# Width-31 depthwise convolution as a two-phase filter on even and odd tokens

### What does this kernel compute?

```python
h = _rmsnorm(x, norm_g[l]) * (1.0 + scale[:, None, :]) + shift[:, None, :]
proj = jnp.einsum("bsd,de->bse", h, w_in[l])
a_b, a_c, a_x, a_z, b_v, b_g, b_z = jnp.split(proj, SPLITS, axis=-1)
y_a = a_b * _causal_depthwise_conv(a_c * a_x, conv_a_w[l]) * jax.nn.silu(a_z)   # width 3
u = b_v * jax.nn.sigmoid(b_g)
u = _causal_depthwise_conv(u, conv_b_w[l]) + conv_b_b[l]                        # width 31
y_b = jax.nn.silu(_layernorm(u, ln_b_g[l], ln_b_b[l])) * jax.nn.silu(b_z)
y = jnp.concatenate([y_a, y_b], axis=-1)
x = x + gate[:, None, :] * jnp.einsum("bse,ed->bsd", y, w_out[l])
# final _rmsnorm(x, final_g); D_MODEL 4096, each mixer 2048 channels, all f32
```

### What does the change do?

With x0 the even-indexed and x1 the odd-indexed inputs of a half and g_j the sum of the two taps 2j and 2j+1, the convolution's two output phases are formed from three shorter filters: x1 with the even taps (16 instructions), x0 with the odd taps (15, 513 wide), and x0 + x1 with the tap sums (16). Four more instructions combine them: 51 instructions of about 512 tokens for 62. The result goes back into `ub`, where `acc` held it before. Each half's tokens are laid out as even ones first, then odd ones, throughout: the host permutes x and the output, the halo is permuted, the tile `ob` has one spare column per quarter, and what went to DRAM as runs of 1024 tokens is stored as two runs of 512. In the width-3 convolution of mixer A one instruction of 1024 becomes two of 512.

```diff
+    NE = (CONV_B + 1) // 2
+    NOPS = CONV_B + 3 + NE + 1
-            taps[(b, k)] = (n, w * CONV_B // len(wins), (w + 1) * CONV_B // len(wins))
+            taps[(b, k)] = (n, w * NOPS // len(wins), (w + 1) * NOPS // len(wins))
...
-        ob = [sb("ob%d" % s, [128, 2 * T + 2]) for s in range(2)]
+        ob = [sb("ob%d" % s, [128, 4 * (H + 1)]) for s in range(2)]
-        ub = [sb("ub%d" % i, [128, T + 30]) for i in range(2)]
-        acc = sb("acc", [128, T])
+        ub = [sb("ub%d" % i, [128, 2 * XW]) for i in range(2)]
+        acc = sb("acc", [128, T + 2])
+        gw = sb("gw", [128, NE])
...
         def both(s):
-            return bass.AP(ob[s], 0, [[2 * T + 2, 128], [T + 2, 2], [1, T]])
+            return bass.AP(ob[s], quad_at("11"), [[4 * (H + 1), 128], [H + 1, 4], [1, H]])
...
                 for k in range(k0, k1):
                     if k == 0:
                         e.wait_ge(d_u[n % 2], 16 * (n // 2 + 1))
+                        e.wait_ge(v_wb, 2)
                         if n > 0:
-                            e.wait_ge(d_v, 16 * n)
-                            e.wait_ge(v_stat, n)
-                        e.wait_ge(v_wb, 1)
-                    for hf in range(2):
-                        out = acc[:, hf * H:(hf + 1) * H]
-                        src = ub[n % 2][:, hf * H + k:hf * H + k + H]
-                        wk = cn["wB"][:, c * CONV_B + k:c * CONV_B + k + 1]
-                        ...
-                            e.wait_ge(v_tap, tapn[0] - 1)
-                            ins = e.scalar_tensor_tensor(out=out, in0=src, scalar=wk, in1=out, op0=ALU.mult,
+                            e.wait_ge(v_conv, n)
+                        wc = cn["wB"][:, c * CONV_B:(c + 1) * CONV_B]
+                        step(e.tensor_tensor(out=gw[:, 0:NE - 1], in0=wc[:, 0:CONV_B - 1:2], in1=wc[:, 1:CONV_B:2],
+                                             op=ALU.add))
+                        step(e.tensor_copy(out=gw[:, NE - 1:NE], in_=wc[:, CONV_B - 1:CONV_B]))
+                    elif k in (CONV_B + 1, CONV_B + 2, CONV_B + 3, NOPS - 1):
+                        e.wait_ge(v_tap, tapn[0])
+                    else:
+                        e.wait_ge(v_tap, tapn[0] - 1)
+                    if k < CONV_B:
+                        j, odd = k // 2, k % 2
+                        out, src = (ds(0, H + 1), x0(j, H + 1)) if odd else (cs, x1(j, H))
...
+                    elif k == CONV_B:
+                        ins = e.tensor_tensor(out=x0(0, XW), in0=x0(0, XW), in1=x1(0, XW), op=ALU.add)
+                    elif k == CONV_B + 1:
+                        ins = e.tensor_tensor(out=x1(0, H), in0=cs, in1=ds(1, H), op=ALU.add)
+                    elif k == CONV_B + 2:
+                        ins = e.tensor_tensor(out=ds(0, H), in0=cs, in1=ds(0, H), op=ALU.add)
+                    elif k == CONV_B + 3:
+                        after()
+                        ins = e.tensor_scalar(out=cs, in0=x0(1, H), scalar1=grp(1), scalar2=bb2[:, c:c + 1],
+                                              op0=ALU.mult, op1=ALU.add)
+                    elif k == CONV_B + 4:
+                        ins = e.scalar_tensor_tensor(out=ds(0, H), in0=x0(0, H), scalar=grp(0), in1=ds(0, H),
+                                                     op0=ALU.mult, op1=ALU.subtract)
+                    elif k < NOPS - 1:
+                        j = k - CONV_B - 3
+                        out = ds(0, H) if j % 2 else cs
+                        ins = e.scalar_tensor_tensor(out=out, in0=x0(j, H), scalar=grp(j), in1=out, op0=ALU.mult,
+                                                     op1=ALU.add)
+                    else:
+                        ins = e.tensor_tensor(out=x0(0, H), in0=cs, in1=ds(0, H), op=ALU.add)
...
-                    step(e.scalar_tensor_tensor(out=tile1(s), in0=ob[s][:, T + 1:2 * T + 1], scalar=wa[1],
-                                                in1=tile1(s), op0=ALU.mult, op1=ALU.add))
+                    for dst, src in ((quad(s, "11"), quad(s, "22", 1)), (quad(s, "21"), quad(s, "12"))):
+                        step(e.scalar_tensor_tensor(out=dst, in0=src, scalar=wa[1], in1=dst, op0=ALU.mult,
+                                                    op1=ALU.add))
...
             def load_u(n):
                 if n >= 2:
-                    e.wait_ge(v_conv, n - 1)
+                    e.wait_ge(v_stat, n - 1)
+                    e.wait_ge(d_v, 16 * (n - 1))
...
-                e.dma_start(out=ub[n % 2][:], in_=u_d[c][:, 2 + p * T:2 + p * T + T + 30]).then_inc(d_u[n % 2], 16)
+                e.dma_start(out=ub[n % 2][:].rearrange("q (f t) -> q f t", t=XW),
+                            in_=u_d[c][:, :, 1 + p * H:1 + p * H + XW]).then_inc(d_u[n % 2], 16)
...
-                e.dma_start(out=v_d[n], in_=acc[:]).then_inc(d_v, 16)
+                e.dma_start(out=by_half(v_d[n]), in_=conv_out(n)).then_inc(d_v, 16)
```

More of the change, by code:

```diff
@@ L17 @@
 T = 2 * H
+HH = HALO // 2
+TH = (CONV_B - 1) // 2
+XW = H + TH
 def build_program(D, NTOK):
@@ L162, in build_program @@
     v_d = nc.dram_tensor("v_d", [2 * CA, 128, T], F32).ap()
-    u_d = nc.dram_tensor("u_d", [CA, 128, HALO + 2 * T], F32).ap()
+    u_d = nc.dram_tensor("u_d", [CA, 128, 2, HH + 2 * H], F32).ap()
     pl_d = nc.dram_tensor("pl_d", [3, 4, 128, KP * H], BF16).ap()
@@ L179, in build_program @@
         yu = sb("yu", [128, 8 * H])
-        ob = [sb("ob%d" % s, [128, 2 * T + 2]) for s in range(2)]
+        ob = [sb("ob%d" % s, [128, 4 * (H + 1)]) for s in range(2)]
         ytmp = sb("ytmp", [128, H])
-        ub = [sb("ub%d" % i, [128, T + 30]) for i in range(2)]
-        acc = sb("acc", [128, T])
+        ub = [sb("ub%d" % i, [128, 2 * XW]) for i in range(2)]
+        acc = sb("acc", [128, T + 2])
+        gw = sb("gw", [128, NE])
+        bb2 = sb("bb2", [128, CA])
         sq = sb("sq", [128, H])
@@ L215, in xfront @@
             if f == 0 and j < 2:
-                return (ub[0][:, 0:T], acc[:])[j]
+                return (ub[0][:, 0:T], acc[:, 0:T])[j]
             if 16 * (j + 1) > 14 * KP:
@@ L247, in ybuf, with quad_at, quad, pair @@
             return aq[:, (n % 2) * H:(n % 2 + 1) * H]
-        def quad(s, name):
-            o = {"11": 0, "21": H, "12": T + 2, "22": T + 2 + H}[name]
+        def quad_at(name):
+            return 1 + ("11", "21", "12", "22").index(name) * (H + 1)
+        def quad(s, name, back=0):
+            o = quad_at(name) - back
             return ob[s][:, o:o + H]
+        def pair(s, name, back=0):
+            return bass.AP(ob[s], quad_at(name) - back, [[4 * (H + 1), 128], [H + 1, 2], [1, H]])
         def tile1(s):
-            return ob[s][:, 0:T]
+            return pair(s, "11")
         def tile2(s):
-            return ob[s][:, T + 2:2 * T + 2]
+            return pair(s, "12")
         def both(s):
-            return bass.AP(ob[s], 0, [[2 * T + 2, 128], [T + 2, 2], [1, T]])
+            return bass.AP(ob[s], quad_at("11"), [[4 * (H + 1), 128], [H + 1, 4], [1, H]])
+        def column(s, at):
+            return bass.AP(ob[s], quad_at("12") + at, [[4 * (H + 1), 128], [H + 1, 2], [1, 1]])
+        def by_half(ap):
+            return ap.rearrange("p (f t) -> p f t", t=H)
+        def conv_out(n):
+            return bass.AP(ub[n % 2], 0, [[2 * XW, 128], [XW, 2], [1, H]])
+        def conv_half(n, hf):
+            return ub[n % 2][:, hf * XW:hf * XW + H]
         def wdram(b):
@@ L546, in csquare @@
             def csquare(n, hf):
-                e.activation(out=sq[:], in_=acc[:, hf * H:(hf + 1) * H], func=AF.Square).then_inc(a_csq, 1)
+                e.activation(out=sq[:], in_=conv_half(n, hf), func=AF.Square).then_inc(a_csq, 1)
             def hsquare(b, k):
@@ L576, in zsquares @@
                         e.wait_ge(v_zs, m - 1)
-                    src = (tile1, tile2)[t](b % 2)
-                    e.activation(out=ub[1][:, hf * H:(hf + 1) * H], in_=src[:, hf * H:(hf + 1) * H],
+                    src = quad(b % 2, ("11", "21", "12", "22")[k])
+                    e.activation(out=ub[1][:, hf * H:(hf + 1) * H], in_=src,
                                  func=AF.Square).then_inc(a_zq, 1)
@@ L757, in conv_taps, with tap, grp @@
                 p, c = divmod(n, CA)
+                x0, x1 = (lambda k, w: ub[n % 2][:, k:k + w]), (lambda k, w: ub[n % 2][:, XW + k:XW + k + w])
+                cs, ds = acc[:, 0:H], (lambda k, w: acc[:, H + k:H + k + w])
+                def tap(k):
+                    return cn["wB"][:, c * CONV_B + k:c * CONV_B + k + 1]
+                def grp(j):
+                    return gw[:, j:j + 1]
                 for k in range(k0, k1):
@@ L769, in conv_taps @@
+                    if k < CONV_B:
+                        j, odd = k // 2, k % 2
+                        out, src = (ds(0, H + 1), x0(j, H + 1)) if odd else (cs, x1(j, H))
                         if k == 0:
-                            ins = e.tensor_scalar(out=out, in0=src, scalar1=wk, scalar2=cn["bB"][:, c:c + 1],
```

(77 more changed lines are left out.)

### What does the profiler show before the change?

The page is one execution under the profiler, slowest core; times in us unless marked ns, Lnnn a source line. Parts: engine busy times, 40 slices in busy tenths (PEclk is TensorE's granted clock), DMA queues, the critical chain, the costliest instruction groups (busy, mean ns, idle before and its releaser), DMA issues.

```text
span 4890.0 us, 67866 instructions; the slowest of 8 cores (4818.1 to 4890.0 us)
## 1 busy us (share of the span) xinstructions
PE 3916.9 (80%) x22818; PEld 1807.6 (37%) x22818; DVE 3294.3 (67%) x4427; ACT 800.7 (16%) x1308; POOL 406.9 (8%) x772
## 2 busy tenths in 40 slices
PE   0149999899999898788777877889897799879892
PEld 0124444444444344344333333334343343333330
DVE  1542223799998987877877777888887566554444
ACT  1101111112111111111112111111111122211110
POOL 1111110000000000011000000000000000000000
PEclk9999999999999999899988888899998899978875
DMA  9799997567677666677676777656565799979988
GB/s 197 150 166 181 182 187 160 132 140 152 141 161 166 136 135 132 142 143 155 124 145 138 146 147 143 121 127 126 118 132 105 189 208 214 212 200 214 231 199 275
DMA packets 277142, 791.51 MB, mean 162 GB/s; under 512 B 33728, under 2 KB 83008, under 8 KB 276800
## 3 DMA queue, kind: packets, MB, share of 16 engines
q0 software_dynamic: 110592, 402.70, 50.2%
q1 hardware_dynamic: 166208, 384.47, 25.6%
HBM read 1022.73 MB, written 166.99 MB: 243 GB/s over the span
## 4 chain that ended last, share of the span: by engine, by line
PE 32%; DMA 26%; DVE 18%; issue 16%; SPq 4%; ACT 1%; DVEq 1%; POOL 0%; ACTq 0%; POOLq 0%
PE psY L408 18%; PE psZ L408 8%; DVE acc L774 5%; PE psX L408 5%; DMA yu<-v_d 5%; DMA yu<-w_ada 4%; DMA aq<-w_ada 4%; DMA yu<-zr_d 3%; DMA pl_d<-aq 3%; SPq L1428 2%; DMA ops<-pl_d 2%; DVE wq L1032 2%; DVE tt L1024 1%; DMA v_d<-acc 1%; DMA outT<-yu 1%
## 5 line engine op out<-in xcount | busy, mean ns | idle before, releaser
L408 PE MATMUL psY<-ops,wq 128*128 128x512 bf16 x6912 | 1613.5, 392 | 219.4 <-DMA ops<-pl_d 89.5
L774 DVE SCALAR_TENSOR_TENSOR acc<-ub,c_wB,acc 128x512 f32<-128x512 f32 x1920 | 1292.3, 746 | 0.0
L408 PEld LDWEIGHTS psY<-ops,wq 128*128 128x128 bf16 x6912 | 691.3, 100 | 1100.8 <-issue 391.0
L408 PE MATMUL psY<-ops,tt 128*128 128x512 bf16 x2304 | 611.9, 426 | 312.4 <-ACT ob L615 304.0
L408 PE MATMUL psZ<-ops,wq 128*128 128x512 bf16 x2304 | 539.9, 389 | 17.3 <-ACT ob L635 15.5
L408 PE MATMUL psX<-ops,wq 128*128 128x512 bf16 x2304 | 544.1, 391 | 0.0
L408 PE MATMUL psZ<-ops,tt 128*128 128x512 bf16 x2304 | 533.1, 385 | 9.7 <-DVE tt L1024 9.6
L408 PEld LDWEIGHTS psY<-ops,tt 128*128 128x128 bf16 x2304 | 242.1, 107 | 649.9 <-issue 465.3
L1225 POOL DMA_DIRECT2D wq<-w_in x448 | 237.5, 530 | 2897.0 <-PE psZ L408 1240.4
L408 PEld LDWEIGHTS psZ<-ops,wq 128*128 128x128 bf16 x2304 | 229.4, 100 | 305.8 <-issue 65.6
L408 PEld LDWEIGHTS psZ<-ops,tt 128*128 128x128 bf16 x2304 | 227.8, 99 | 292.8 <-issue 49.6
(11 more groups left out here) (156 smaller groups left out, 2467.0 us busy)
## 6 DMA issues: line engine op xcount, KB each, us to landing
wq<-w_in POOLq DMA_DIRECT2D x448, 512.0 KB, 7.2
wq<-w_out POOLq DMA_DIRECT2D x128, 512.0 KB, 14.0
yu<-w_ada POOLq DMA_DIRECT2D x102, 512.0 KB, 18.7
aq<-w_ada POOLq DMA_DIRECT2D x90, 512.0 KB, 8.6
raw_d<-ob SPq DMA_DIRECT2D x32, 1024.0 KB, 10.4
yu<-xT SPq DMA_DIRECT2D x64, 512.0 KB, 5.9
yu<-raw_d SPq DMA_DIRECT2D x118, 256.0 KB, 6.9
ops<-pl_d SPq DMA_DIRECT2D x12, 2048.0 KB, 27.0
```

Of the source, the lines that this page charges most:

```text
L408: ins = e.matmul(out[:, 0:H], lhsT=weights[j], rhs=op(j, r), start=(start and j == 0), stop=(stop and j == KP - 1), skip_group_check=True)
L774: ins = e.scalar_tensor_tensor(out=out, in0=src, scalar=wk, in1=out, op0=ALU.mult, op1=ALU.add)
```

### How fast was the old version?

| what | value |
|---|---|
| median of three runs | 4878.21 us |
| the profiled execution: its own time | 4891.51 us |
| the profiled execution: span of the slowest core (core 5) | 4890.0 us |
| TensorE matmul busy | 3916.9 us, 80% |
| VectorE busy | 3294.3 us, 67% |
| ScalarE busy | 800.7 us, 16% |
| mean granted TensorE clock, this core | 0.911 |
| DMA moved | 791.51 MB, mean 162 GB/s |

### What did the forecast say?

No engine alone bounds about 1000 to 3800 us; TensorE and VectorE wait in turn. 237 us removed, 20 to 30 added, net about 210; just over half gained: 4878 - 115 = 4763 us, range 4680 to 4850.

### What happened to the run time?

New time over old: 0.9766, so faster.

The changed kernel takes 4770.73 us against 4886.62 us for the kernel before, medians of ten runs of each side by side. The ratio is 0.9766 with a 95% interval of 0.9745 to 0.9787. That is 116 us less on the median and 114 us by the ratio. The medians hold a few disturbed runs, which the ratios leave out; so what follows compares kernels by ratios.

A forecast was written before the change was run, and what follows sets the result against it.

The forecast's parts named there:

- 352 instructions at 0.673 us, 237 us of VectorE: In the convolution jobs, eleven instructions fewer in each of 32 jobs, at 0.673 us each, remove 237 us of VectorE work.
- Added work of 20 to 30 us: One more half-width instruction and dependent step per width-3 convolution, four dependent steps and two tap sums per job: 20 to 30 us.
- Just over half of it is on the path, 115 of 210 us: Of about 210 us net VectorE work saved in the convolution jobs, just over half, about 115 us, shortens the kernel.
- taps ahead of the psZ wait only lengthen the wait: Where VectorE already waits for psZ, 257 us in all, a shorter run of taps before it only lengthens that wait.
- the round trips: Loads and stores through DRAM in the chain of the convolution stretch, about 1000 to 3800 us, keep their time.
- Stores in two runs counted as nothing: The stores split into two runs, where VectorE isn't short, were counted as no change in time.
- The output projection doesn't move: The output projection, where VectorE isn't short, was counted as no change in time.
- A busier TensorE gets a lower clock: With less idle time, TensorE may be granted a little less clock; no size was given.

### Why was the prediction right?

The forecast was 4763 us (4680 to 4850) from 4878 us, 115 us gained; measured were 4771 us and 116 us. The mechanism was right in the main, the closeness of the number is luck in part: the share of the saved work that would show was assumed and not worked out, and the reason given for it failed. The main cause of the gain is the one it named: 352 fewer VectorE instructions. They are eleven fewer in each of the 32 jobs of the width-31 convolution. With eleven idle instructions per job put back into the changed kernel, it took 1.003 (0.998 to 1.008) of the time of before, and with eleven left out of each job of the old kernel, that took 0.974 (0.969 to 0.978), the same as the change's 0.977 within the intervals. The layout and the shifted waits made no gain that these runs show.

Point by point:

- **352 instructions at 0.673 us, 237 us of VectorE.** Right. VectorE's busy time fell by 230 us. The 0.673 us is 1292.3 us over 1920, the pitch of chained instructions; the 746 ns of one overlap with the next.
- **Added work of 20 to 30 us.** Nearly right in size, 23 us: 7 us of busy time (237 less 230; the halved step of the width-3 convolution alone went from 41.1 to 45.3 us) and 16 us of idle time in front of the four dependent steps. Not in the sum was a wait that went away: 15 us ahead of the old first tap, mostly for the store of the job before. So the net is nearer to 230 than to 210 us.
- **Just over half of it is on the path, 115 of 210 us.** The measured size was 116 of about 230, a half. The two small errors, the net and this share (0.55 for 0.50), cancelled. The share itself was a guess, so that it came so near is luck.
- **The reason given for that share: taps ahead of the psZ wait only lengthen the wait.** (psZ is the product that VectorE adds next.) This step failed. With 352 idle instructions put into the changed kernel, all ahead of that wait, they cost 163 us; put late in the block 138 us, and spread as the taps are 127 us, each known to 15 to 27 us. So the place ahead of the wait is no cheaper than the others. The wait did grow with the change, from 276 to 335 us over the jobs' blocks (median of the cores), but it is a result and not the place of the loss.
- **What held the other half back.** Two kinds of blocks, of the 92 over which the jobs are spread. In 32 of them TensorE was at its floor already (26.6 us or less per block) and they took 811 us before, 812 after; by their number, an estimate, a third of the 237 us fell on them. And in the 23 blocks 67 to 89, at 36 us each, ScalarE waited some 300 us for loads of `v_d` in front of the evictions that TensorE needs: VectorE had 56 us less to do, the stretch was 7 to 15 us shorter, as one counts. With all loads from DRAM for the 64 steps that form `y` in the first half of the tokens left out of both kernels, these blocks differed by 57 us and the whole kernels by 189 us (with an uncertainty of 31), where with the loads it was 114. So the forecast was right to leave the round trips their time. It had them as one term among several, and left out the blocks at TensorE's floor altogether.
- **Stores in two runs counted as nothing.** Not contradicted. SyncE's DMA queue carries 199,232 packets for 166,208, the loads of `co_d` land after 7.1 us for 4.8 and those of `v_d` after 9.8 for 9.4. The new layout with 62 instructions per job took 13 us more than the old with 62, and the old with 51 took 15 us less than the new; the intervals (half a per cent) are wider than that, and the dependent steps are in it too, so it stays open.
- **The output projection doesn't move.** Right: from block 112 on 1013 us before, 1015 after, as medians of the eight cores.
- **A busier TensorE gets a lower clock.** Not in the mean: it was 0.908 and 0.914 before, as the medians of the two dies' cores, and 0.916 and 0.921 after. Clock is lost after gaps, as the next part but one shows, but not there alone: on the slowest core of the kernel before it was 0.83 from 4350 to 4750 us, with TensorE busy for 374 of the 400 us, and 0.92 on core 1 in the same window. From block 112 on that slowest core took 1049 us for 1013 in the median. So a stretch is better compared over all cores than on one. What lowered the clock there wasn't followed.

The Trainium skill, in the page "VectorE: DVE Perf Modes" (the part on what SBUF-source operations pay per instruction), gives (N+151)/0.96 ns for a float32 sum of two tensors, 691 ns at 512; the trace agrees, with 692 ns for such sums. The same part advises long tiles since each instruction pays a fixed cost. Here two halves of 512 took 2 x 750 ns where one of 1024 took 1284, 216 ns more, so the trace agrees; and a width-31 filter in fewer instructions of the same length gains by its count alone.

### What carries over to other kernels?

When two engines take turns, the sum of work saved says little and the idle time before an instruction says even less, since spare time collects in whatever wait comes next. Time each unit of the work (here a block, by its first eviction) and sort the units by what holds them: those at the floor of the other engine gave back nothing, those held by round trips through memory 7 to 15 of 56 us, and the others carried the gain. Take each core's stretch by its own marks: with a window taken from the cores' medians and laid over one core (2305 to 3145 us before, 2242 to 3066 us after) those 56 us come out as 71. And a second change may be worth more after the first: leaving out the loads of the steps that form `y` took 146 us off the kernel before and 221 us off the changed one (1 to 0.9701, and 0.9766 to 0.9312, of 4871 us).

### What did the runs show of the hardware?

A gap on TensorE costs more than its length. In the kernel before, after 10.9 us of idleness the next product of 16 matmuls takes 5.76 us, and the one after it 3.62 us:

```profile
2233.85 5.76 PE L408 MATMUL psY<-ops,tt 128*128 128x512 bf16 x16 [10.88 <-ACT ob L615]
2239.45 3.62 PE L408 MATMUL psZ<-ops,wq 128*128 128x512 bf16 x16
```

The granted clock over the gap, just after the restart, and then (the number ahead of the DMA share):

```profile
2222.00:2233.00 11.00, 0.54 (x16) 0.48 (x16) 2.11 (x4) 2.13 (x3) 0.53 (x1) 0.62 0.65 152
2234.00:2236.00 2.00, 2.00 (x6) 0.68 (x5) 2.00 (x4) 0.08 (x1) 0.00 (x0) 0.50 0.00 0
2240.00:2250.00 10.00, 10.00 (x63) 4.71 (x61) 6.69 (x10) 0.90 (x2) 1.05 (x2) 1.00 0.48 92
```

It had fallen to 0.50, that is 1.2 GHz, while the engine was idle, and was 1.00, 2.4 GHz, again after the first product. Over blocks 67 to 89 of the kernel before (2305 to 3145 us) this adds up: the product that waits for the eviction took 125.6 us where another of the same 368 matmuls took 83.2.

```profile
L408 PE MATMUL psY<-ops,tt 128*128 128x512 bf16 x368 | 125.6, 517 | 168.3 <-ACT ob L615 168.3
...
L408 PE MATMUL psZ<-ops,tt 128*128 128x512 bf16 x368 | 83.2, 379 | 2.8 <-DVE tt L1024 2.8
```

So behind 168 us of waiting came 42 us more in slow matmuls. In the changed kernel the waiting product took 123.4 us in these blocks, after 161 us of waiting; with the loads of the y steps left out it took 103.3 us, after 45 us, and the granted clock in the stretch was 0.95 for 0.86. The Trainium skill has two states in "TensorE: Matmul & The Clock Gate", in the section on what is actually happening: 1.2 GHz when idle, 2.4 GHz once busy. The trace agrees, with 0.50 after the gap and 1.00 behind the first product. The section also puts the penalty of the ramp from one to the other, for modelling, at under 1% of a typical kernel's span. Here the wait comes back in each block: in this stretch it was 42 of 840 us, 5%. Over the whole kernel before, the waiting product took 611.9 us and the other 533.1, so 79 us or 1.6% of the span, and for this kernel the measurement decides.
